# A routed expert stage that adds into the output by its transfers, in a decoder layer on one core

**Trace summary.** One profiled execution on the slowest core, in us unless ns is written; L12 is line 12 of the kernel. 1 busy time (PEld: TensorE's weight loads), 2 busy tenths in 40 slices (PEclk: granted clock), 3 DMA queues, 4 the chain that ended last, 5 costly groups with the idle time before them and its releaser, 6 DMA issues. The chain is left out here.

```text
span 1958.8 us, 16078 instructions
## 1 busy us (share of the span) xinstructions
PE 1760.4 (90%) x5928; PEld 877.3 (45%) x5928; DVE 621.8 (32%) x982; ACT 290.5 (15%) x559; POOL 100.8 (5%) x117
## 2 busy tenths in 40 slices
PE   7999999999898788999799999841999999999990
PEld 4555444444465554444455555520444444444430
DVE  2222299941256663000234343335001000000004
ACT  2111101111111452000112111100011111111110
POOL 1000000000000000000000000004011111111100
PEclk9999999999999899999899999875999999999995
DMA  5010110100220403100200000033799999999966
GB/s 204 22 44 1 54 43 32 43 32 32 86 79 9 194 1 132 32 22 11 86 11 11 11 22 11 11 161 136 278 409 422 420 416 424 411 417 412 413 240 258
DMA packets 44457, 296.49 MB, mean 151 GB/s; under 512 B 5611, under 2 KB 6075, under 8 KB 31714
## 3 DMA queue, kind: packets, MB, share of 16 engines
q1 hardware_dynamic: 33266, 261.72, 33.4%
q0 software_dynamic: 9968, 29.62, 3.9%
q10 hardware_dynamic: 1152, 4.19, 0.5%
HBM read 276.01 MB, written 23.70 MB: 153 GB/s over the span
## 5 line engine op out<-in xcount | busy, mean ns | idle before, releaser
L1816 PE MATMUL psum<-arena 128*128 128x512 f32 (+1 forms) x1024 | 337.9, 596 | 1.3 <-DVE arena L1872 1.3
L406 PE MATMUL psum<-arena 128*128 128x512 f32 x704 | 302.9, 592 | 1.6 <-PEq L158 1.6
L1292 PE MATMUL psum<-arena 128*128 128x512 f32 x512 | 227.8, 599 | 2.4 <-DVE arena L1373 1.3
L1816 PEld LDWEIGHTS psum<-arena 128*128 128x128 f32 (+1 forms) x1024 | 132.2, 164 | 184.3 <-issue 182.6
L406 PEld LDWEIGHTS psum<-arena 128*128 128x128 f32 x704 | 133.6, 190 | 169.2 <-issue 169.2
L260 PE MATMUL psum<-arena 128*128 128x512 f32 x384 | 167.8, 596 | 1.3 <-DVE arena L296 1.3
L1148 PE MATMUL psum<-arena 128*128 128x512 f32 x384 | 165.0, 592 | 1.6 <-DVEq L104 1.6
L1292 PEld LDWEIGHTS psum<-arena 128*128 128x128 f32 x512 | 96.6, 192 | 113.4 <-issue 108.3
L501 DVE SCALAR_TENSOR_TENSOR arena<-arena 128x1024 f32<-128x1024 f32 x90 | 115.6, 1284 | 7.3 <-issue 0.4
L1148 PEld LDWEIGHTS psum<-arena 128*128 128x128 f32 x384 | 72.9, 190 | 93.1 <-issue 93.1
L260 PEld LDWEIGHTS psum<-arena 128*128 128x128 f32 x384 | 72.5, 191 | 91.1 <-issue 89.4
(11 more groups left out here) (235 smaller groups left out, 1478.1 us busy)
## 6 DMA issues: line engine op xcount, KB each, us to landing
arena<-w_gu SPq DMA_DIRECT2D x64, 2048.0 KB, 11.6
arena<-w_down SPq DMA_DIRECT2D x32, 2048.0 KB, 11.3
arena<-w_feat SPq DMA_DIRECT2D x22, 512.0 KB, 3.2
arena<-x SPq DMA_DIRECT2D x16, 512.0 KB, 3.5
arena<-ca_wkv SPq DMA_DIRECT2D x8, 1024.0 KB, 7.2
arena<-yc SPq DMA_DIRECT2D x8, 1024.0 KB, 15.1
arena<-w_out SPq DMA_DIRECT2D x1, 6144.0 KB, 18.3
arena<-ca_wq POOLq DMA_DIRECT2D x2, 2048.0 KB, 14.4
```

The source lines that it names most:

```text
L406: ins = pe.matmul(e.PS[:, 2 * j + h, :], W[j][:, k, :], HT[:, k, 512 * h:512 * h + 512], start=k == 0, stop=k == KD - 1)
L1292: ins = pe.matmul(out[:, 512 * h:512 * h + 512], src[:, k, :], w[h][:, k, :], start=k == 0, stop=k == KD - 1)
L1816: ins = pe.matmul(out, XT[p][:, k, 0:tokens_], WGU[p][:, k, c * EH:(c + 1) * EH], start=k == 0, stop=k == KD - 1)
```

**Timings so far.**

- device time, median of 3 (lowest to highest): 1961.22 us (1960.38 to 1961.25)
- the profiled execution, its own time: 1960.45 us
- its span: 1958.8 us
- TensorE matmuls busy (PE): 1760.4 us, 90% of the span
- VectorE busy (DVE): 621.8 us, 32%
- ScalarE busy (ACT): 290.5 us, 15%
- mean granted TensorE clock: 0.955
- HBM read, written: 276.01 MB, 23.70 MB

**Reference program.**

```python
x = x + hybrid_mixer(rms_norm(x, norm_mix), ...)
h = rms_norm(x, norm_ca)
q = rms_norm((h @ wq).reshape(b, s, 4, 256), q_norm)
sc = einsum('bshe,bmhe->bhsm', q, k) * 256 ** -0.5
o = einsum('bhsm,bmhe->bshe', softmax(sc), v)
x = x + o.reshape(b, s, 1024) @ wo
h = rms_norm(x, norm_ffn)
group = argmax(softmax(h @ wg + bg))                    # 4 groups of 8 experts
e_p, e_loc = top_k(softmax(e_logits[group]), 2)
gates = g_p * e_p / sum(e_p)
for each chosen (token, expert):
    hid = silu(h @ w_gate[expert]) * (h @ w_up[expert])
    x[token] += gate * (hid @ w_down[expert])
```

**Patch.** In cross-attention the probabilities are normalised before their transposition, and the product with the values is computed already transposed; the start of the stage is reordered so that the second tile's transposes and projection stand between the first tile's steps. `X1` is stored to the output during this stage. In routing, the lists of token numbers, output rows and gates are computed on chip, by products of a one-hot matrix of places with a matrix of values; the table in HBM is still written, for the overflow stage, but inside the expert stage, and so is the list of overflow blocks. The order of the experts (`line_ready`) is worked out at the start of the expert stage. Gathers skip empty places by a bounds check. A scatter adds into the output in HBM, and each waits until the one before it has landed. The buffer `yc` and the final stage are gone. Cut to its core:

```diff
 # cross-attention, TensorE
+                pe.wait_ge(S.pn_ready, done(t))
                 transposes(W_, PR, S.pT_psum)
...
                 for h in range(CA_H):
-                    for m in range(2):
-                        ins = pe.matmul(S_[:, CA_D * h:CA_D * h + CA_D], PT[:, 2 * h + m, :], VM[:, m, CA_D * h:CA_D * h + CA_D], start=m == 0, stop=m == 1)
-                ins.then_inc(S.o_psum, 1)
-                if nxt:
-                    project(Q_, HT, WQ, 1, KD // 2, KD // 2 + 2)
-                pe.wait_ge(S.on_ready, done(t))
-                pe.wait_ge(S.h3T_ready, done(t - 1))
-                transposes(T_, O, S.oT_psum)
-                if nxt:
-                    project(Q_, HT, WQ, 1, KD // 2 + 2).then_inc(S.q_psum, 1)
+                    for c in range(2):
+                        for m in range(2):
+                            ins = pe.matmul(S_[:, (2 * h + c) * P:(2 * h + c + 1) * P], VM[:, m, CA_D * h + c * P:CA_D * h + (c + 1) * P], PT[:, 2 * h + m, :],
+                                            start=m == 0, stop=m == 1)
+                ins.then_inc(S.oT_psum, 1)
+                if nxt and not first:
+                    project(Q_, HT, WQ, 1, KD // 2).then_inc(S.q_psum, 1)
...
 # cross-attention, VectorE
-            def denominators(t):
+            def p_norm(t):
                 v.wait_ge(S.p_ready, done(t))
                 v.tensor_reduce(den, heads(PR), AX, ALU.add)
                 v.drain()
                 v.reciprocal(den, den)
                 v.drain()
+                v.tensor_tensor(heads(PR), heads(PR), bc(den.unsqueeze(2), [P, CA_H, MEM]), ALU.mult).then_inc(S.pn_ready, 1)
...
-                v.tensor_tensor(heads(O), heads(S_), bc(den.unsqueeze(2), [P, CA_H, CA_D]), ALU.mult).then_inc(S.on_ready, 1)
...
 # routing, TensorE
+            for k in range(2):
+                for t in range(NT):
+                    pe.wait_ge(S.oh_ready, k * NT + t + 1)
+                    ins = pe.matmul(PIX.rearrange("p x c -> p (x c)"), POH[k][t], VAL[k][:, t, :, :].rearrange("p x c -> p (x c)"), start=k + t == 0, stop=k * NT + t == 2 * NT - 1)
+            ins.then_inc(S.ix_psum, 1)
+            pe.wait_ge(S.shift_ld, 16)
+            pe.wait_ge(S.ix_ready, 1)
+            pe.matmul(PSH.rearrange("p x c -> p (x c)"), SHIFT, IXF[:, N_BIG:, :].rearrange("p x c -> p (x c)"), start=True, stop=True).then_inc(S.sh_psum, 1)
...
 # routing, VectorE
+            for k, oh in enumerate((OH1, OH2)):
+                op(T, oh, row3(RANK, NT, NE), ALU.mult)
+                red(RK[:, k, :], T, ALU.add)
+                op(T, oh, pos, ALU.mult)
+                red(PO[:, k, :], T, ALU.add)
+            for k, g in enumerate((g1, g2)):
+                op(T, over(RK[:, k, :], NE), row3(e.rowp("iota_e", NE), NT, NE), ALU.is_equal)
+                v.tensor_tensor(VAL[k][:, :, :, 0], T, over(TOK[:, 0, :], NE), ALU.mult)
+                v.tensor_tensor(VAL[k][:, :, :, 1], T, over(TOK[:, 1, :], NE), ALU.mult)
+                v.tensor_tensor(VAL[k][:, :, :, 2], T, over(g, NE), ALU.mult)
+                for t in range(NT):
+                    v.tensor_scalar(POH[k][t], IOTA, PO[:, k, t:t + 1], None, ALU.is_equal).then_inc(S.oh_ready, 1)
+                v.drain()
...
 # experts, GpSimd
+                if x >= 1:
+                    g.wait_ge(y_st[1 - p], 16 * ((x + 1) // 2))
                 g.indirect_dma_start(out=out, out_offset=bass.IndirectOffsetOnAxis(ap=IXI[:, r, 1:2], axis=0), in_=src,
-                                     in_offset=None, bounds_check=rows - 1, oob_is_err=False).then_inc(y_st[p], 16)
+                                     in_offset=None, bounds_check=rows - 1, oob_is_err=False, compute_op=ALU.add).then_inc(y_st[p], 16)
...
+                if x == 0:
+                    g.wait_ge(S.row_ready, 1)
+                for n in range(4 * x, min(4 * x + 4, 2 * NT)):
+                    table(n)
                 if x >= 1:
-                    if x >= 2:
-                        g.wait_ge(y_st[x % 2], 16 * (x // 2))
                     scatter(x - 1)
...
 # experts, VectorE
+            who_stands_where()
             tokens_out(0)
             for x in range(NE):
                 p = x % 2
                 if x + 1 < NE:
                     tokens_out(x + 1)
+                if x == 0:
+                    table_rows()
+                if x == 2:
+                    blocks_over()
+                if x == 3:
+                    blocks_up_to()
+                if x == 4:
+                    block_places()
+                if x == 5:
+                    block_rows()
                 v.wait_ge(S.g_silu, x + 1)
...
-def phase_final(nc, e):
```

More of the change, by code:

```diff
@@ L50 @@
 TS = SEQ + P
-SKIP = 1 << 20
+SKIP = 4 * SEQ
 PC = {}
@@ L1211, in _ @@
         def _(sp):
[L1212 to L1216, removed]
+            for t in range(NT):
+                sp.wait_ge(S.x_ready, done(t))
+                sp.dma_start(e.d.out[t * P:(t + 1) * P, :], X1[:, t, :]).then_inc(S.x_st, 16)
+                sp.wait_ge(S.h3_ready, done(t))
+                sp.dma_start(e.d.h3[t * P:(t + 1) * P, :], H3[t % 2]).then_inc(h3_st[t % 2], 16)
             for p in (0, 1):
                 sp.wait_ge(h3_st[p], 16 * (NT // 2 + 1))
+            sp.wait_ge(S.x_st, 16 * NT)
         @block.gpsimd
@@ L1248, in start @@
                 norm_h(0)
+                norm_h(1)
                 q_out(0, 0)
@@ L1320, in start @@
                 project(Q_, HT, WQ, 1).then_inc(S.q_psum, 1)
+                h_transposed(1)
+                pe.wait_ge(S.hT_ready, done(1))
+                project(Q_, HT, WQ, 0, 0, KD // 2)
                 q_transposed(0)
-                h_transposed(1)
+                project(Q_, HT, WQ, 0, KD // 2).then_inc(S.qa_psum, 1)
                 pe.wait_ge(e.ca_ld.kv_ld, 32)
                 scores(0)
+                project(Q_, HT, WQ, 1, 0, KD // 2 + 2)
                 pe.wait_ge(S.wo_ld, 16)
@@ L1328, in body @@
             def body(t, p, i, nxt, nxt2):
-                if nxt:
+                first = isinstance(t, int) and t == 0
+                if nxt and not first:
                     pe.wait_ge(S.hT_ready, done(t + 1))
@@ L1335, in body @@
                 pe.wait_ge(S.x_ready, done(t - 1))
+                pe.wait_ge(S.pn_ready, done(t))
                 transposes(W_, PR, S.pT_psum)
-                if nxt:
+                if nxt and first:
+                    project(Q_, HT, WQ, 1, KD // 2 + 2).then_inc(S.q_psum, 1)
+                elif nxt:
                     project(Q_, HT, WQ, 1, 0, KD // 2)
@@ L1386, in gain_h, with q_squares @@
                 gain(HT, Q_, "g_ca").then_inc(S.hT_ready, 1)
-            def q_norm(t):
+            def q_squares(t, between=None):
                 v.wait_ge(S.q_out, done(t, 2))
@@ L1391, in q_norm @@
                 v.drain()
+                if between:
+                    between()
                 v.tensor_reduce(qs, heads(SQ), AX, ALU.add).then_inc(S.qss_ready, 1)
+            def q_norm(t):
                 v.wait_ge(S.qr_ready, done(t))
@@ L1423, in start @@
                 gain_h(0)
+                scale_h(1)
+                q_squares(0, lambda: gain_h(1))
                 q_norm(0)
-                scale_h(1)
                 q_gain(0)
-                gain_h(1)
                 shift(0)
@@ L1493, in new @@
         return r
+    at = AT_HT + 2 * D + NE * 4
+    e.late = dict(RANK=new(NE), M3=new(NE, NE), T3=new(NE, NE), COUNT=new(NE), RK=new(2, NT), PO=new(2, NT), g1=new(NT), g2=new(NT),
+                  CR=new(NE), CNT=new(NE), NO=new(NE), CO=new(NE), LINE=new(NE), TO=new(NE, MAX_OVER + 1), OL=new(4, MAX_OVER + 1),
+                  TX=new(MAX_OVER + 1, NE), S1=new(NT))
+    assert at <= e.at_LG
+    at = e.at_exp
     EL, OH1, OH2, AS, CUM, T = (new(NT, NE) for _ in range(6))
     OG, EG, TG = new(NT, NG), new(NT, NG), new(NT, NG)
[L1496 to L1502, removed]
+    gmax, gsum, rank, l1, l2, r, s1 = (new(NT) for _ in range(7))
+    keep = e.at_over + 4 * (MAX_OVER + 1) + NE
+    ROW, SLOT = A(keep, 2, NT, 4), A(keep + 2 * NT * 4, 2, NT)
+    assert keep + 2 * NT * 5 <= AT_QT
+    e.rowi, e.sloti = ROW.bitcast(I32), SLOT.bitcast(I32)
+    IOTA, SHIFT, TOKI, TOK = new(P), new(P), new(2, NT), new(2, NT)
+    VAL = [new(NT, NE, 3) for k in range(2)]
+    POH = [[new(P) for t in range(NT)] for k in range(2)]
+    IXF, HALF = new(NE, 3), new(2)
+    IX = e.IX = A(AT_HT + 2 * D, NE, 4)
+    assert AT_HT + 2 * D + NE * 4 <= e.at_LG
+    KEY = new(NE)
+    RANK, M3, T3, COUNT, RK, PO, g1, g2 = (e.late[n] for n in ("RANK", "M3", "T3", "COUNT", "RK", "PO", "g1", "g2"))
+    OL = e.late["OL"]
+    rowi = e.rowi
     PG, PN = e.PS[:, 0, 0:NT * NE], e.PS[:, 1, 0:NE]
-    S = e.sems("route", "iota_done g_ready g_exp e_ready e_exp a_ready pos_psum row_ready tab_st cnt_psum")
-    OV = A(e.at_over, 4, MAX_OVER + 1)
+    PIX, PSH = e.PS[:, 2, 0:3 * NE].rearrange("p (x c) -> p x c", c=3), e.PS[:, 3, 0:3 * (NE - N_BIG)].rearrange("p (x c) -> p x c", c=3)
```

(126 more changed lines are left out.)

104 lines of the change are left out of this document (20 added, 84 removed).

**Forecast.** The prediction took TensorE to bound cross-attention and the expert stage. Cross-attention -10, routing -19 with 7 given back at the first experts (-12), and the final stage -34 made -56: 1905 us, between 1891 and 1920.

**Effect.** The edit saved 2.3% of the run time.

The changed kernel takes 1915.16 us (median of 4 executions, 1913.6 to 1918.78) against 1960.95 us before (1960.38 to 1961.25). The ratio is 0.9769, with a 95% interval of 0.9753 to 0.9786: 46 us faster, where 56 were forecast. The profiled execution is the slowest of the four; its span is 1917.1 us.

A forecast was written before the change was run, and what follows sets the result against it.

The forecast's parts named there:

- Cross-attention, forecast 10 us: Cross-attention stage: dropped transposes 6 us over seven tiles, reordered start about 3 us, tail about 1 us; sum -10.
- steady tiles: Cross-attention: dropping eight transposes of attended values saves some 0.85 us of pitch per tile; seven tiles give 6 us.
- The reordered start: Start of cross-attention, where TensorE idles 6.08 us: the reordered work should fill about 3 us net.
- The tail gave 1.9 us where 1 was forecast: End of cross-attention: it loses a multiply and its hand-over, about 1 us.
- Routing, forecast 19 us: Routing, before the experts' first tokens: on-chip lists bring these near 1344 instead of 1363, -19.
- the one-hot products: Routing: the one-hot matmuls and their copies take an estimated 3 to 5 us.
- Given back at the first experts, forecast 7 us: First experts: overflow-list pieces of 4 to 7 us exceed a 3.65 us hiding place, giving back about 7.
- The tail, forecast 34 us: End of kernel: final stage's 35.7 us removed, last adding scatter maybe 1 to 2 us later; sum -34.
- the expert stage itself stays bound by TensorE: Expert stage: about 17 us an expert on TensorE, so a scatter waiting for its predecessor stays hidden.
- The strongest other way named, 20 us for a scatter: Expert stage: 20 us adding scatters pace all 32 experts, some 96 us more, ending near 2001; slower overall had 0.04.

**Why the prediction was right, and where it missed.**

The main cause of the measured 46 us is that the final stage is gone, 27 us net. In the kernel before it filled the last 35.7 us, from its first load to the end of the span. With it put back into the changed kernel, and plain scatters with it, the time is 1942.21 us instead of 1915.16. The stage by itself is worth 36.9 us, against a changed kernel whose scatters write without adding (1905.36 us), and the adding takes up to 9.8 of them back. The rest is 11 us from cross-attention alone (1950.98 against 1962.13) and 9 from the on-chip lists (1942.21 against 1950.98). The three make 47, since the kernel before took 1962 us beside these runs and 1961 beside the changed one.

The forecast was 1905 us, 56 less than before; 1915.16 lies inside its range of 1891 to 1920. Step by step:

- **Cross-attention, forecast 10 us:** right, 8.9 us in the traces and 11 by itself; 1.9 us of the difference are the clock, as the last section says. The forecast dropped a tile's transposes from TensorE, and steady tiles shrank from 41.83 to 41.07 us, 0.76 each where 0.85 was forecast. The reordered start gave 1.7 us where 3 were forecast: in place of the one wait of 6.08 us there are five short ones for VectorE and ScalarE, 5.1 us in sum. The tail gave 1.9 us where 1 was forecast.
- **Routing, forecast 19 us:** right, by lists that are built on chip. TensorE starts on the tokens 44.5 us after the last router matmul instead of 65.2, so 20.7 us sooner. No trip of the table through HBM and no overflow list stand ahead of the first gather. One term was sized wrongly: the one-hot products took 6.9 us, where 3 to 5 were the estimate with their copies. It did no harm, because they run beside the VectorE work that feeds them and end 2.3 us behind it.
- **Given back at the first experts, forecast 7 us:** VectorE's pieces of work stand in front of the product that TensorE waits for. The mechanism was right, the size too small; it is 10.0 us. The waits behind the pieces are 3.17 us (2.00 before), 2.04, 2.07 and 1.57, together 6.9 us more than before and so what the forecast counted. It left out that TensorE's clock fell after two of these gaps. Two gate products took 15.60 us instead of 13.90, 3.4 us together.
- **The tail, forecast 34 us:** right, the store and final sum are gone. From the last down-projection's end it fell from 52.9 to 19.9 us, 33.0.
- **The step that failed is "the expert stage itself stays bound by TensorE".** It was read from the fact that TensorE had no gap there, and the forecast checked only the order: whether a scatter that waits for its predecessor would stay hidden. It did. The strongest other way named, 20 us for a scatter, did not happen either; the median landing was 11.6 us with about 17 us to spend. But the DMA engines were as full as TensorE before the change: busy share 1.00 to 1.01 in every window from 1450 us to 1850, at 411 to 424 GB/s. An adding scatter holds them longer for the same counted bytes. The loads of the weights fell behind by 2.5% against plain scatters, their landing grew from 15.8 us (1500 to 1600) over 21.8 to 26.7 (1700 to 1800), and at 1764 TensorE began to wait. That cost 10.5 us in the profiled execution. With the addition alone taken out of the scatters the kernel took 1905.36 us, 9.8 less, and no wait for weights was left. This kernel lacks the cost that the forecast had left out, so it should come out near the forecast's 1905; that it does so to the microsecond is luck, since routing gave 1.7 us more and the first experts took 3 more than forecast.

The windows show it (us, then busy time of TensorE, its weight load, VectorE, ScalarE, GpSimd, the granted clock, DMA share, GB/s). First the kernel before, with its queue of weights in this window (packets, MB, share):

```profile
1600.00:1700.00 100.00, 100.00 (x343) 42.49 (x342) 8.51 (x12) 10.62 (x18) 12.06 (x12) 1.00 1.01 418
q1 hardware_dynamic: 2590, 37.70, 90.2%
```

The changed kernel:

```profile
1500.00:1600.00 100.00, 100.00 (x343) 42.49 (x342) 8.52 (x12) 10.64 (x18) 15.75 (x12) 1.00 1.02 406
1600.00:1700.00 100.00, 100.00 (x343) 42.50 (x342) 8.51 (x12) 10.64 (x18) 15.74 (x12) 1.00 1.01 400
1700.00:1800.00 100.00, 98.39 (x337) 41.29 (x335) 7.01 (x11) 10.64 (x18) 15.75 (x12) 1.00 1.00 392
```

TensorE and the DMA share stand at full at once, and TensorE still reads 100 in the first two windows, while the weights already come late. The delay builds up for some 250 us before it can be seen in TensorE. The total rate in the last column is not the measure of it, since half of its fall is empty rows that are no longer gathered. The weights' own queue is: 36.88, 36.85 and 36.60 MB in these three windows, against 37.80, 37.70 and 37.73 in the kernel before.

The Trainium skill, DMA: Bandwidth & Descriptors, "Rules for kernel authors", says that an accumulating DMA reads its destination and writes it later, so that one must wait for the earlier DMA's semaphore. The kernel does wait, and that wait held GpSimd up only once, 11.4 us at the second last scatter; no run here leaves it out.

**What to carry to other kernels.**

An engine without gaps does not prove that it alone sets the pace: look at the DMA share of the same window and at the loads' time to landing. When TensorE and the DMA engines are both full, price every change on both. A transfer's cost is not its counted bytes: scatters that add raised the share of gathers and scatters from 7.9 to 12.5% of the DMA engines' time for the same data and cost up to 9.8 us, and gathers that skipped 4.2 MB of empty rows saved no time. Work moved off an idle stretch into a busy stage is free only where the wait that it stands in front of has that much slack, and each gap can cost more than its length through the clock.

**What the runs showed of the hardware.**

- A short gap can cost TensorE its full clock. In the changed kernel, after the 3.17 us gap at the second expert the granted clock was 0.57 in the next 4 us, so mostly 1.2 GHz, and 1.00 after that; the gap of 2.04 us at the fourth expert was followed by 0.67. The gap of 2.07 us at the fifth cost nothing: its gate products took 7.09 us as before. Nor did the gap of 2.00 us at the second expert in the kernel before, whose gate products took 13.90 us. The windows of the changed kernel:

```profile
1357.00:1361.00 4.00, 4.00 (x9) 1.74 (x8) 0.00 (x0) 0.60 (x1) 3.03 (x4) 0.57 0.61 251
1361.00:1365.00 4.00, 4.00 (x11) 1.81 (x10) 0.00 (x0) 0.00 (x0) 3.00 (x3) 1.00 0.47 127
...
1399.00:1403.00 4.00, 4.00 (x8) 1.73 (x7) 0.00 (x0) 0.00 (x0) 3.02 (x3) 0.67 0.98 395
```

- The same code took two lengths with the moment at which the clock came back. The changed cross-attention was 354.5 us long in the traces of four kernels and 352.6 in those of three, with a first projection of 17.0 us in the one group and 15.9 in the other, and the last but one set of router matmuls of 3.60 against 1.95 us. Between 941 and 944 us, some 3 to 7 us into that projection, the granted clock was still 0.50 (1.2 GHz) in the changed kernel and already 1.00 (2.4 GHz) in the kernel where only cross-attention was changed. Each kernel was traced once, so a difference of 1.9 us between two of these traces need not come from an edit.
- An indirect DMA that adds costs GpSimd more to issue as well, 1574 ns in the median against 1001 for the plain one, and it lands later, after 11.6 us against 9.3. A row that an indirect gather skips by its bounds check is still counted as a packet, a small one: 10880 packets either way, of which 1017 more were under 512 B with the skipping.
